# A two-layer diffusion trunk: rows scaled during the first modulation, column steps of two tiles together, one modulation job moved, transposes between the halves of the out-projection

## Chip, core and metric

The kernel runs on one core of one Trainium2 chip. The metric is the device time of one execution in microseconds (us); the time of a kernel is the median of several executions.

## What is computed

Two layers work on 512 tokens of 1024 values: 256 latent tokens (`x`) and 256 context tokens (`ctx`). Everything is fp32. Cut to what matters here:

```python
for l in range(2):
    mod, mod_c = silu(c) @ w_ada[l] + b_ada[l], silu(c_ctx) @ w_ada[l] + b_ada[l]   # 6 x 1024 values each
    sh1, sc1, gt1, sh2, sc2, gt2 = split(mod, 6)          # likewise for mod_c
    h = rms(x, n1_g) * (1 + sc1) + sh1                    # norm1, modulated; ctx likewise
    z = h @ w_in[l]                                       # 1024 x 2944, all heads at once
    o = [attention(z), neighbourhood_attention(z), retention(z)]
    x = x + gt1 * (head_norm(o) @ w_out[l])               # "merge" and out-projection
    h2 = rms(x, n2_g) * (1 + sc2) + sh2                   # norm2
    x = x + gt2 * moe(h2)                                 # router, top 2 of 16 experts
return rms(x, final_g)                                    # latent tokens only
```

The last layer needs the context tokens as keys and values only, so its out-projection and experts work on the 256 latent tokens.

## The kernel before

**Tiles.** The tokens are four tiles of 128 (0 and 1 latent, 2 and 3 context), held in `X`. `q_tiles(l)` is 4 in layer 0 and 2 in layer 1.

**Weights.** All weights pass through a ring of six slots of 2 MB (`ring`). SP issues the loads in the order of the list `STREAM`; the load of block b waits until block b-6 is used (semaphore `w_used`). One line issues them all, L460. Before the first block of layer 0's `w_in` SP waits until the five small loads of norm columns have landed (`in_cols`), and before the second block of layer 1's `w_in` until the expert rows have been gathered.

**Modulation jobs.** A layer's modulation vector is 12 jobs of 512 columns. A job is `ada_parts` on TensorE (eight products, 16 instructions at L545, into four row groups of a PSUM bank), a copy of that bank into the job's ring slot (L1350 on VectorE, or L1262 on ScalarE in the routing stage), `ada_total` on TensorE (L551, adds the groups and frees the slot), and `ada_biased` on VectorE, which adds the bias row. GpSimd then writes the result to `mod_scratch` in memory, from where it is read back in the form that a stage needs: as columns (`norm_cols`, L1951 to L1953) or spread over the partitions. Jobs 0 to 3 are the shift and scale of norm1 of layer 0; 4 and 5 its gate; 12 to 15 are shift and scale of norm1 of layer 1, and job 20 is part of layer 1's norm2 scale. Job 20 (`ADA_COMBINE`) has its place between the experts of layer 0 and `w_in` of layer 1. Jobs 12 and 13 (layer 0) and 21 (layer 1) run after the retention, before the out-projection (`ADA_MERGE`).

**Norm1.** For each tile: ScalarE takes the root of the mean square (L969, L971), VectorE scales the row (L1317, L1318), TensorE transposes it (L569, 8 transposes, which this text calls T), ScalarE and VectorE apply shift and scale per column to one half each (`cols_moved`, L999 and L1325), ScalarE rounds the result to `h_hi` (L1005) and VectorE forms the rest `h_lo` (L1284). The projection (L598 to L600, three products per tile and chunk of `w_in`, with the weights split in the same way at L1022 and L1284) starts with a pass over tiles 0 and 1, then one over tiles 2 and 3. In layer 1 the second pass needs 128 of the 512 columns. Before norm1 of layer 1, `combine` adds each tile's expert rows to `X` (L1170 on ScalarE; L1803 and twice L1284 on VectorE).

**Merge.** After the retention ScalarE squares the heads (L1244), VectorE sums them (`merge_sums`, L1521), ScalarE takes the root (L1252), and VectorE scales a tile's row (`merge_row`, L1528 and five L1284). TensorE transposes the rows, ScalarE and VectorE copy them out of PSUM (`rows_moved`, L989 and L1345; all sums must be done first, since the squares lie in the same buffer), and `out_projection` (L728) multiplies in two halves of 16 instructions per tile. VectorE adds each half to `X` (`x_update`, two L1284); half j of the out-projection waits for update j-2, since the banks are two. `x_update` of tile 0 waits for the write of `ADA_MERGE`'s jobs to `mod_scratch`, as it uses the buffer from which they are written.

**Routing and experts.** TensorE computes norm2's router products, modulation jobs 14 to 16, ranks, jobs 17 to 19, then the slot tokens (L760). GpSimd gathers the rows of the first tile, and TensorE transposes them (L769) and runs the experts (L795, L821, L836).

The order of the work on every engine is the order in which the code of its block is written; nothing reorders it.

## Time and profile before

| what | us |
|---|---|
| median of 3 runs | 1424.79 |
| the three runs | 1424.79, 1470.15, 1421.96 |
| the profiled execution | 1419.47 |
| its span, first to last instruction | 1417.7 |
| TensorE busy | 1155.7 (82%) |
| VectorE busy | 510.0 (36%) |
| ScalarE busy | 364.8 (26%) |

The profiled execution is the one that all rows below come from. Busy time of TensorE includes time at the lower clock; the mean granted clock was 0.896 of full speed. By position in the span: norm1 of layer 0 ends with the first product at 67.9 us, the out-projection of layer 0 runs from 371 to 429 us, the experts from 486 to 771 us, the projection of layer 1 starts at 815.5 us, its out-projection at 1063 us, its experts at 1136 us, and the output is written at the end.

### The profile page before, as it was taken

Reading aid. Unit: us, or ns where it says so; the run is one execution under the profiler, and the core shown is the slowest. Engines: PE = TensorE matmul, PEld = TensorE weight load, DVE = VectorE, ACT = ScalarE, POOL = GpSimd, SP = SyncE. Lnnn points to the kernel's source line nnn. Section 1 sums busy time; section 2 is a strip of 40 time slices with the busy share of each in tenths; the row PEclk is TensorE's granted clock in tenths of the full one; section 3 lists DMA queues with packets and bytes.
Section 4 is the critical chain, followed back from the end, with each engine's and each line's share of the span. In section 5 each row is a group of like instructions: output and inputs, shape, how many; then the busy total and the mean of one; then the engine's idle time right before and its main releaser. Section 6 shows DMA issues by size and latency. Waiting matters only on the chain.

```text
span 1417.7 us, 13888 instructions
## 1 busy us (share of the span) xinstructions
PE 1155.7 (82%) x5392; PEld 690.6 (49%) x5392; DVE 510.0 (36%) x1021; ACT 364.8 (26%) x700; POOL 118.9 (8%) x190
## 2 busy tenths in 40 slices
PE   2499999999699599999876189999978697787770
PEld 0178786666346255555322078876744332233320
DVE  1443465555645433433000563464443600000002
ACT  1242235453111123323000442244521010001001
POOL 1100012001101200000000100030001000000001
PEclk9799999999897799999999569999759599999995
DMA  9871337027705899999998911362014299999973
GB/s 327 293 224 60 119 110 232 1 73 262 260 31 212 331 361 347 342 352 366 428 429 336 344 52 61 119 198 100 16 40 180 91 386 427 427 428 428 427 309 119
DMA packets 73607, 341.91 MB, mean 241 GB/s; under 512 B 6420, under 2 KB 8499, under 8 KB 61244
## 3 DMA queue, kind: packets, MB, share of 16 engines
q1 hardware_dynamic: 55712, 284.18, 51.8%
q0 software_dynamic: 16960, 53.88, 10.7%
q10 hardware_dynamic: 864, 2.87, 0.6%
q8 instruction: 48, 0.79, 0.2%
q14 instruction: 23, 0.19, 0.0%
HBM read 326.07 MB, written 24.67 MB: 247 GB/s over the span
## 4 chain that ended last, share of the span: by engine, by line
PE 62%; DMA 19%; DVE 10%; ACT 3%; SPq 2%; issue 2%; POOL 0%; POOLq 0%; DVEq 0%; ACTq 0%
DMA sb_ring<-in_w_exp 16%; PE ps L795 16%; PE ps L728 6%; PE ps L598 5%; PE ps L599 5%; PE ps L600 5%; PE ps L661 3%; PE ps L702 3%; PE ps L636 3%; PE ps L685 2%; SPq L460 2%; DVE sb_r L1284 2%; PE ps L651 2%; DVE sb_z L1284 2%; PE ps L545 2%
## 5 line engine op out<-in xcount | busy, mean ns | idle before, releaser
L795 PE MATMUL ps<-sb_ring,sb_z 128*64 128x512 f32 (+2 forms) x1216 | 298.6, 630 | 42.4 <-DMA sb_ring<-in_w_exp 38.5
L795 PEld LDWEIGHTS ps<-sb_ring,sb_z 128*64 128x64 f32 (+2 forms) x1216 | 112.3, 147 | 211.2 <-issue 210.7
L598 PE MATMUL ps<-sb_win_hi,sb_h_hi 128*128 128x512 f32 (+3 forms) x368 | 143.6, 390 | 32.9 <-DVE sb_win_lo L1284 30.9
L599 PE MATMUL ps<-sb_win_lo,sb_h_hi 128*128 128x512 f32 (+3 forms) x368 | 141.9, 386 | 0.0
L600 PE MATMUL ps<-sb_win_hi,sb_h_lo 128*128 128x512 f32 (+3 forms) x368 | 141.6, 385 | 0.0
L1284 DVE TENSOR_TENSOR sb_win_lo<-sb_ring,sb_win_hi 128x512 fp32r<-128x512 f32 (+1 forms) x112 | 73.1, 672 | 121.8 <-ACT sb_win_hi L1022 121.8
L836 PE MATMUL ps<-sb_ring,sb_r 128*64 128x512 f32 (+1 forms) x480 | 91.5, 639 | 25.4 <-DMA sb_ring<-in_w_exp 25.4
L1022 ACT ACTIVATE sb_win_hi<-sb_ring 128x512 fp32r<-128x512 f32 (+1 forms) x112 | 66.8, 613 | 145.4 <-PE ps L600 145.4
L598 PEld LDWEIGHTS ps<-sb_win_hi,sb_h_hi 128*128 128x128 f32 x368 | 73.5, 200 | 48.9 <-issue 31.2
L1759 DVE COPY sb_z<-ps 128x512 f32<-128x512 f32 x20 | 13.8, 692 | 223.4 <-PE ps L836 212.5
L545 PE MATMUL ps<-sb_ring,sb_c_col 128*32 128x512 f32 x384 | 65.3, 751 | 34.0 <-DMA sb_ring<-in_w_ada 31.0
L728 PE MATMUL ps<-sb_ring,sb_transposed 128*128 128x512 f32 x192 | 83.4, 593 | 0.0
L599 PEld LDWEIGHTS ps<-sb_win_lo,sb_h_hi 128*128 128x128 f32 x368 | 73.7, 200 | 11.1
L600 PEld LDWEIGHTS ps<-sb_win_hi,sb_h_lo 128*128 128x128 f32 x368 | 73.5, 200 | 11.6
L1284 DVE TENSOR_TENSOR sb_z<-sb_z,ps 128x512 f32<-128x512 f32 (+2 forms) x22 | 14.3, 649 | 171.9 <-PE ps L795 171.8
L836 PEld LDWEIGHTS ps<-sb_ring,sb_r 128*64 128x64 f32 (+1 forms) x480 | 32.7, 134 | 82.7 <-issue 79.9
L1098 ACT ACTIVATE sb_z<-ps 128x512 f32<-128x512 f32 x20 | 11.9, 597 | 210.1 <-PE ps L769 210.1
L551 PE MATMUL ps<-sb_ring,sb_constants 128*2 128x512 f32 x48 | 30.0, 725 | 37.9 <-DVE sb_ring L1350 36.5
L728 PEld LDWEIGHTS ps<-sb_ring,sb_transposed 128*128 128x128 f32 x192 | 36.1, 190 | 43.7 <-issue 43.5
L1284 DVE TENSOR_TENSOR sb_w_lo<-sb_ring,sb_w_hi 128x512 fp32r<-128x512 f32 x64 | 41.9, 689 | 39.6 <-ACT sb_w_hi L1131 39.6
L661 PE MATMUL ps<-sb_z,sb_r 128*128 128x64 f32 x400 | 51.3, 268 | 0.1
L2042 POOL DMA_DIRECT2D y_scratch<-sb_z x20 | 10.9, 546 | 481.6 <-DVE sb_z L1759 481.6
(198 smaller groups left out, 1458.8 us busy)
## 6 DMA issues: line engine op xcount, KB each, us to landing
sb_ring<-in_w_exp SPq DMA_DIRECT2D x96, 2048.0 KB, 17.8
sb_ring<-in_w_ada SPq DMA_DIRECT2D x24, 2048.0 KB, 12.0
sb_ring<-in_w_in SPq DMA_DIRECT2D x10, 2048.0 KB, 17.9
y_scratch<-sb_z POOLq DMA_DIRECT2D x20, 512.0 KB, 10.9
sb_ring<-in_w_out SPq DMA_DIRECT2D x4, 2048.0 KB, 9.5
y_scratch<-in_zeros POOLq DMA_DIRECT2D x15, 512.0 KB, 14.9
sb_z<-mod_scratch POOLq DMA_DIRECT2D x10, 512.0 KB, 5.5
sb_ring<-in_w_in SPq DMA_DIRECT2D x2, 1536.0 KB, 7.0
```

Source lines behind the costliest of these rows:

```text
L545: last = mm(ps[j:j + 32, ada_bank(job, bank0), :], c_col[:, k, :], w[:, k, :], start=(k < 4), stop=(k >= 4))
L598: mm(o, x_hi, w_hi[:, lo:hi], start=(k == 0), stop=False)
L599: mm(o, x_hi, w_lo[:, lo:hi], start=False, stop=False)
L600: last = mm(o, x_lo, w_hi[:, lo:hi], start=False, stop=(k == KD - 1))
L636: last = mm(bank[:, 0:P * len(u["keys"])], q, k[:, P * u["keys"][0]:], start=True, stop=True)
L661: last = mm(ps[:, 4 + n % 2, 0:HD], R2[:, 1, (n % 2) * HALF + c * P:(n % 2) * HALF + (c + 1) * P], z[:, kt, u["v"]:u["v"] + HD], start=(c ...
L702: last = mm(ps[:, 7 - 2 * (head % 2), t * HD:(t + 1) * HD], w, z[:, kt, R_V + HD * r:R_V + HD * (r + 1)], start=(x == 0), stop=(x == len(p ...
L728: last = mm(ps[:, 6 + half, :], T[:, k, t * P:(t + 1) * P], w[:, k, :], start=(k == 0), stop=(k == KD - 1))
L795: last = mm(ps[at, m, :], xgT[n % 2][:, k, at], ring[:, blocks[half] % RING, k * F:(k + 1) * F], start=(k == 0), stop=(k == KD - 1))
L836: last = mm(ps[at, 2 + c, :], act_pair[n % 2][:, k, at], ring[:, blocks[half] % RING, k * D + c * HALF:k * D + (c + 1) * HALF], start=(k = ...
L1022: A(win_hi[:, u % WIN_UNITS, 0:c], ring[:, b % RING, k * c:(k + 1) * c], ACT.Copy).then_inc(win_rounded, 1)
L1284: return V.tensor_tensor(o, a, b, op)
```

## The change

Four things change.

1. **Norm1 of layer 0.** All four rows are squared and scaled early, tiles 2 and 3 in a buffer of their own (`norm_buf`), tiles 0 and 1 before the copies of the first modulation jobs. TensorE transposes tiles 0 and 1 between `ADA_START` and `ADA_NORM`. SP no longer waits for the norm columns before the first load of `w_in`.
2. **Norm1 of both layers.** `cols_moved` is split: the column steps of tiles 0 and 1 come first, then the two roundings (`cols_rounded`), then the two rests (`cols_rest`). In layer 1, `combine` of tiles 0 and 1 runs back to back, and `combine` of tiles 2 and 3 comes after the first four chunks of `w_in` are split.
3. **Job 20** moves from `ADA_COMBINE` to the end of `ADA_SLOTS` in the routing stage of layer 0, with its load, its write and its bias row.
4. **Merge.** VectorE copies `ADA_MERGE`'s parts before the sums. Row 0 is moved as soon as the sums are done, the out-projection starts with row 0 alone, and row t+1 is transposed between the two halves of tile t. The bias steps of `ADA_MERGE` come after row 1 is moved. Row 3 is scaled after `x_update` of tile 0.

The diff, cut to its core (eight columns of indentation removed):

```diff
...
 ADA_ROUTE = [range(14, 17), range(22, 23)]
-ADA_SLOTS = [range(17, 20), range(23, 24)]
-ROUTE_BANK = {14: 0, 15: 2, 16: 3, 17: 4, 18: 5, 19: 6, 22: 0, 23: 2}
-ADA_COMBINE = range(20, 21)
+ADA_SLOTS = [range(17, 21), range(23, 24)]
+ROUTE_BANK = {14: 0, 15: 2, 16: 3, 17: 4, 18: 5, 19: 6, 20: 1, 22: 0, 23: 2}
 _ada_first = [0] * (DEPTH * N_ADA)
...
 STREAM = [("ada", ADA_START), ("ada", ADA_NORM), ("win", 0), ("ada", ADA_RET), ("ada", ADA_MERGE[0]), ("wout", 0),
-  ("ada", ADA_ROUTE[0]), ("ada", ADA_SLOTS[0]), ("moe", 0), ("ada", ADA_COMBINE), ("win", 1),
+  ("ada", ADA_ROUTE[0]), ("ada", ADA_SLOTS[0]), ("moe", 0), ("win", 1),
   ("ada", ADA_MERGE[1]), ("wout", 1), ("ada", ADA_ROUTE[1]), ("ada", ADA_SLOTS[1]), ("moe", 1)]
...
         return Z[0:2, job * HALF:(job + 1) * HALF]
+    if job == 20:
+        return R1[0:2, 1, HALF:]
     if 16 <= job < 20:
...
     return R3[0:2, 1, (job % 2) * HALF:(job % 2 + 1) * HALF]
+
+def norm_buf(n):
+
+    return Z[:, 3072 + 1024 * n:4096 + 1024 * n] if n in (2, 3) else rowbuf[:, n % 2, :]
...
         for n in range(N_WIN):
-            if l == 0 and n == 0:
-                sp.wait_ge(in_cols, 16 * 5)
             if l and n == 1:
...
         overflow(sp, l, ov_tile, lambda: sp.wait_ge(w_used, MOE0[l] + N_MOE))
-        if l == 0:
-            ada(ADA_COMBINE)
...
             pe.wait_ge(rowT_dve, n - 1)
-        src = rowbuf[:, n % 2, :].rearrange("p (c k) -> p k c", k=KD)
+        src = norm_buf(n).rearrange("p (c k) -> p k c", k=KD)
         for half in range(2):
...
         first = ROWS_BEFORE[l, "norm1"]
-        rows_transposed(first)
-        rows_transposed(first + 1)
-        pe.wait_ge(ada_ev, (ADA_COMBINE if l else ADA_NORM)[-1] + 1)
+        if l:
+            rows_transposed(first)
+            rows_transposed(first + 1)
+        else:
+            pe.wait_ge(ada_ev, ADA_NORM[-1] + 1)
         job = PROJ_BEFORE[l]
...
-    def out_projection(l, t):
+    def out_projection(l, t, between):
         n = ROWS_BEFORE[l, "merge"] + t
...
             w = ring[:, b % RING, :].rearrange("p (k c) -> p k c", k=KD)
+            if half:
+                between()
             for k in range(KD):
...
     ada(ADA_START)
+    rows_transposed(0)
+    rows_transposed(1)
     ada(ADA_NORM)
...
         nq = q_tiles(l)
-        if l:
-            ada(ADA_COMBINE)
         projection(l)
...
         retention(l)
-        ada(ADA_MERGE[l])
+        for job in ADA_MERGE[l]:
+            ada_parts(job)
         if l == 0:
             pe.wait_ge(ada_ev, ADA_RET[-1] + 1)
-        for t in range(2):
-            rows_transposed(ROWS_BEFORE[l, "merge"] + t)
+        for job in ADA_MERGE[l]:
+            ada_total(job)
+        rows_transposed(ROWS_BEFORE[l, "merge"])
         for t in range(nq):
-            out_projection(l, t)
-            if t + 2 < nq:
-                rows_transposed(ROWS_BEFORE[l, "merge"] + t + 2)
+            out_projection(l, t, lambda: rows_transposed(ROWS_BEFORE[l, "merge"] + t + 1) if t + 1 < nq else None)
             if nq > 2 and t == 2:
...
             act.wait_ge(moe_x, sum(q_tiles(m) for m in range(l - 1)) + t + 1)
-        if n >= 2:
+        if n >= NT:
             act.wait_ge(rowT_mm, 2 * (n - 1))
-        if what == "norm1" and t >= 2:
+        if what == "norm1" and l and t >= 2:
             act.wait_ge(h_split, NT * l + t - 1)
...
             act.wait_ge(h2_out[n % 2], h2_stored(n, n % 2))
-        square_sqrt(X[:, t, :], rowbuf[:, n % 2, :], k)
+        square_sqrt(X[:, t, :], norm_buf(n), k)
...
+    def cols_rounded(l, t):
+        n = ROWS_BEFORE[l, "norm1"] + t
+        row = rowbuf[:, n % 2, :].rearrange("p (k c) -> p k c", k=KD)
         act.wait_ge(rowT_act, n + 1)
...
         norm_stat(l, "norm1", 1)
-        cols_moved(l, 0)
         if l:
             combine(0, (2,))
-        norm_stat(l, "norm1", 2)
+        else:
+            norm_stat(l, "norm1", 2)
+            norm_stat(l, "norm1", 3)
+        cols_moved(l, 0)
         cols_moved(l, 1)
+        cols_rounded(l, 0)
+        cols_rounded(l, 1)
         act.wait_ge(w_used, win_block(l, 0))
...
         if l:
+            norm_stat(l, "norm1", 2)
             combine(0, (3,))
-        norm_stat(l, "norm1", 3)
+            norm_stat(l, "norm1", 3)
         win_rounds(l, 0, range(WIN_UNITS, KD))
-        cols_moved(l, 2)
-        cols_moved(l, 3)
+        for t in (2, 3):
+            cols_moved(l, t)
+            cols_rounded(l, t)
         if l == 0:
...
         link(V.reciprocal(rstd[:, k:k + 1], rstd[:, k:k + 1]))
-        V.tensor_scalar(rowbuf[:, n % 2, :], X[:, t, :], rstd[:, k:k + 1], None, ALU.mult).then_inc(row_ready, 1)
+        V.tensor_scalar(norm_buf(n), X[:, t, :], rstd[:, k:k + 1], None, ALU.mult).then_inc(row_ready, 1)
...
+    def cols_rest(l, t):
+        row = rowbuf[:, (ROWS_BEFORE[l, "norm1"] + t) % 2, :].rearrange("p (k c) -> p k c", k=KD)
         dve.wait_ge(h_round, NT * l + t + 1)
...
         else:
-            dve.wait_ge(in_brow[job % 2], 16 * row_uses(18 + job % 2 if 14 <= job < 20 else job))
+            dve.wait_ge(in_brow[job % 2], 16 * row_uses(20 - job % 2 if 14 <= job <= 20 else job))
         dve.wait_ge(w_used, ADA_BLOCK[job] + 1)
...
     link(V.tensor_scalar(lg[:, 2, :], acc, 256.0, None, ALU.mult))
+    scaled_row(0, 0)
+    scaled_row(0, 1)
     ada_moved(ADA_START)
...
         if l == 0:
-            ada_moved(ADA_NORM)
-            scaled_row(l, 0)
-            scaled_row(l, 1)
-            norm_cols(0)
+            scaled_row(l, 2)
+            scaled_row(l, 3)
             dve.wait_ge(in_tables, 16)
...
             link(V.tensor_scalar(qk_gain[:, :, 0, :], qk_gain[:, :, 0, :], HD ** -0.5, None, ALU.mult))
+            ada_parts_kept(ADA_NORM[0])
+            ada_biased(ADA_NORM[0])
+            ada_parts_kept(ADA_NORM[1])
+            norm_cols(0)
         else:
             combine(0, (0,))
-            ada_moved(ADA_COMBINE)
-            dve.wait_ge(mod_out[ADA_COMBINE[-1] % 2], 16 * row_uses(ADA_COMBINE[-1]))
-            norm_cols(1)
             combine(0, (1,))
...
             scaled_row(l, 1)
-        for t in range(NT):
+            dve.wait_ge(mod_out[0], 16 * row_uses(20))
+            dve.wait_ge(mod_out[1], 16 * row_uses(19))
+            norm_cols(1)
+        cols_moved(l, 0)
+        if l == 0:
+            ada_biased(ADA_NORM[1])
+        cols_moved(l, 1)
+        if l:
+            dve.wait_ge(*full(win_block(l, 0)))
+        cols_rest(l, 0)
+        cols_rest(l, 1)
+        win_rests(l, 0, range(WIN_UNITS))
+        if l:
+            combine(0, (2,))
+            scaled_row(l, 2)
+            combine(0, (3,))
+            scaled_row(l, 3)
+        win_rests(l, 0, range(WIN_UNITS, KD))
+        for t in (2, 3):
             cols_moved(l, t)
-            if t == 1:
-                win_rests(l, 0, range(WIN_UNITS))
-            if t + 2 < NT:
-                if l:
-                    combine(0, (t + 2,))
-                scaled_row(l, t + 2)
-            if t == 1:
-                win_rests(l, 0, range(WIN_UNITS, KD))
+            cols_rest(l, t)
         projection(l)
...
         n2 = ROWS_BEFORE[l, "norm2"]
+        for job in ADA_MERGE[l]:
+            ada_parts_kept(job)
         merge_sums(l, 0)
...
             merge_sums(l, t)
+        dve.wait_ge(mg_ss, sum(q_tiles(m) for m in range(l)) + nq)
+        rows_moved(n, 0)
         merge_row(l, 1)
-        ada_moved(ADA_MERGE[l])
-        rows_moved(n, 0)
         rows_moved(n + 1, 1)
-        for t in range(2, nq):
-            merge_row(l, t)
+        for job in ADA_MERGE[l]:
+            ada_biased(job)
+        if nq > 2:
+            merge_row(l, 2)
         dve.wait_ge(in_gate, 32 * (2 * l + 1))
...
         if nq > 2:
+            merge_row(l, 3)
             rows_moved(n + 2, 2)
...
             row_out(job)
-        for job in (18, 19) if l == 0 else (22, 23):
+        for job in (19, 20) if l == 0 else (22, 23):
             pool.wait_ge(mod_out[job % 2], 16 * row_uses(job))
         if l == 0:
-            brow(ADA_COMBINE[0])
             norm_cols(1)
...
                                         ).then_inc(yg_in[t], 16)
-        if l == 0:
-            modulation_out(ADA_COMBINE)
-        else:
+        if l:
             dma(R3[:, 0, :], bcast(g["final_g"])).then_inc(fin_in, 16)
...
         pool.wait_ge(fin_ready, t + 1)
...
```

In the listings below, `sb_r` is one of the buffers r1 to r3, and a row ending in x8 stands for eight instructions.

VectorE in norm1 of layer 0, before: from the bias step of job 5 to the first chunks of `w_in`.

```order
L1317 RECIPROCAL sb_row_rstd<-sb_row_rstd 128x1
L1318 TENSOR_SCALAR sb_r<-sb_x,sb_row_rstd 128x1024
L1317 RECIPROCAL sb_row_rstd<-sb_row_rstd 128x1
L1318 TENSOR_SCALAR sb_r<-sb_x,sb_row_rstd 128x1024
L1307 SCALAR_TENSOR_TENSOR sb_norm_cols<-sb_norm_cols 128x8
L1309 SCALAR_TENSOR_TENSOR sb_norm_cols<-sb_norm_cols 128x8
L1842 TENSOR_SCALAR sb_qk_gain<-sb_qk_gain 128x2x64
L1325 TENSOR_SCALAR sb_r<-ps,sb_norm_cols 128x128 x4
L1284 TENSOR_TENSOR sb_h_lo<-sb_r,sb_h_hi 128x8x128
...
L1325 TENSOR_SCALAR sb_r<-ps,sb_norm_cols 128x128 x4
L1284 TENSOR_TENSOR sb_h_lo<-sb_r,sb_h_hi 128x8x128
L1284 TENSOR_TENSOR sb_win_lo<-sb_ring,sb_win_hi 128x512 x4
```

And now, from the first scaled row of the kernel on:

```order
L1331 RECIPROCAL sb_row_rstd<-sb_row_rstd 128x1
L1332 TENSOR_SCALAR sb_r<-sb_x,sb_row_rstd 128x1024
L1331 RECIPROCAL sb_row_rstd<-sb_row_rstd 128x1
L1332 TENSOR_SCALAR sb_r<-sb_x,sb_row_rstd 128x1024
L1366 COPY sb_ring<-ps 128x512 x2
...
L1366 COPY sb_ring<-ps 128x512
L1321 SCALAR_TENSOR_TENSOR sb_norm_cols<-sb_norm_cols 128x8
L1323 SCALAR_TENSOR_TENSOR sb_norm_cols<-sb_norm_cols 128x8
L1339 TENSOR_SCALAR sb_r<-ps,sb_norm_cols 128x128 x4
L1298 TENSOR_TENSOR sb_z<-ps,sb_z 2x512
```

The two scaled rows stand before the modulation copies (L1366), and two column groups of four (L1339) come before any rest.

VectorE at the start of layer 1, before: from `combine` of tile 0 to the rest of tile 0.

```order
L1803 SCALAR_TENSOR_TENSOR sb_z<-sb_z,sb_route_w 128x1024
L1284 TENSOR_TENSOR sb_z<-sb_z 128x1024
L1284 TENSOR_TENSOR sb_x<-sb_x,sb_z 128x1024
L1350 COPY sb_ring<-ps 128x512
L1284 TENSOR_TENSOR sb_r<-ps,sb_r 2x512
L1307 SCALAR_TENSOR_TENSOR sb_norm_cols<-sb_norm_cols 128x8
L1309 SCALAR_TENSOR_TENSOR sb_norm_cols<-sb_norm_cols 128x8
L1803 SCALAR_TENSOR_TENSOR sb_z<-sb_z,sb_route_w 128x1024
L1284 TENSOR_TENSOR sb_z<-sb_z 128x1024
L1284 TENSOR_TENSOR sb_x<-sb_x,sb_z 128x1024
L1317 RECIPROCAL sb_row_rstd<-sb_row_rstd 128x1
L1318 TENSOR_SCALAR sb_r<-sb_x,sb_row_rstd 128x1024
```

And now, from `combine` of tile 1 on:

```order
L1819 SCALAR_TENSOR_TENSOR sb_z<-sb_z,sb_route_w 128x1024
L1298 TENSOR_TENSOR sb_z<-sb_z 128x1024
L1298 TENSOR_TENSOR sb_x<-sb_x,sb_z 128x1024
L1331 RECIPROCAL sb_row_rstd<-sb_row_rstd 128x1
L1332 TENSOR_SCALAR sb_r<-sb_x,sb_row_rstd 128x1024
L1331 RECIPROCAL sb_row_rstd<-sb_row_rstd 128x1
L1332 TENSOR_SCALAR sb_r<-sb_x,sb_row_rstd 128x1024
L1321 SCALAR_TENSOR_TENSOR sb_norm_cols<-sb_norm_cols 128x8
L1323 SCALAR_TENSOR_TENSOR sb_norm_cols<-sb_norm_cols 128x8
L1339 TENSOR_SCALAR sb_r<-ps,sb_norm_cols 128x128 x8
L1298 TENSOR_TENSOR sb_h_lo<-sb_r,sb_h_hi 128x8x128 x2
L1298 TENSOR_TENSOR sb_win_lo<-sb_ring,sb_win_hi 128x512 x4
```

The copy and the bias step of job 20 that stood between `combine` of tile 0 and of tile 1 are gone, and the norm columns come after both scaled rows.

TensorE around the start of the out-projection of layer 0, before:

```order
L545 MATMUL ps<-sb_ring,sb_c_col 32x512 x16
L551 MATMUL ps<-sb_ring,sb_constants 2x512 x2
L569 MATMUL ps<-sb_constants,sb_r 128x128 x16
L728 MATMUL ps<-sb_ring,sb_transposed 128x512 x16
L569 MATMUL ps<-sb_constants,sb_r 128x128 x8
L728 MATMUL ps<-sb_ring,sb_transposed 128x512 x16
L569 MATMUL ps<-sb_constants,sb_r 128x128 x8
```

And now:

```order
L546 MATMUL ps<-sb_ring,sb_c_col 32x512 x16
L552 MATMUL ps<-sb_ring,sb_constants 2x512 x2
L570 MATMUL ps<-sb_constants,sb_r 128x128 x8
L733 MATMUL ps<-sb_ring,sb_transposed 128x512 x8
L570 MATMUL ps<-sb_constants,sb_r 128x128 x8
L733 MATMUL ps<-sb_ring,sb_transposed 128x512 x16
L570 MATMUL ps<-sb_constants,sb_r 128x128 x8
```

One group of eight transposes stands before the first half (L733, eight products as 16 instructions over a half), and the next one behind that half.

## Rows read from the trace of the kernel before

**Rows 1.** The page, part 4: the chain that ended last, share of the span.
```profile
PE 62%; DMA 19%; DVE 10%; ACT 3%; SPq 2%; issue 2%; POOL 0%; POOLq 0%; DVEq 0%; ACTq 0%
```

**Rows 2.** Timeline, norm1 of layer 0: start us, us, engine, line, operation, [idle before].
```profile
49.12 0.56 POOL L1951 DMA_DIRECT2D sb_norm_cols<-mod_scratch  x1 [4.04 <-DMA mod_scratch<-sb_z]
53.08 45.56 SPq L460 DMA_DIRECT2D sb_ring<-in_w_in  x6
57.02 1.51 ACT L999 ACTIVATE sb_r<-ps,sb_norm_cols 128x128 f32<-128x128 f32 x4 [34.02 <-PE ps L569]
65.89 1.23 DVE L1284 TENSOR_TENSOR sb_h_lo<-sb_r,sb_h_hi 128x1024 fp32r<-128x1024 f32 x1 [1.18 <-ACT sb_h_hi L1005]
67.86 0.77 PE L598 MATMUL ps<-sb_win_hi,sb_h_hi 128*128 128x512 f32 x1 [10.06 <-DVE sb_win_lo L1284]
```

**Rows 3.** DMA issues up to 130 us: KB each, median us from issue to landing.
```profile
sb_norm_cols<-mod_scratch POOLq DMA_DIRECT2D x4, 4.0 KB, 2.1
mod_scratch<-sb_z POOLq DMA_DIRECT2D x1, 8.0 KB, 5.2
```

**Rows 4.** All transfers to and from `mod_scratch` in the span.
```profile
DMA to landing us min/median/max: 1.6/5.7/14.5
```

**Rows 5.** Timeline, merge of layer 0.
```profile
349.72 3.99 PE L545 MATMUL ps<-sb_ring,sb_c_col 128*32 128x512 f32 x29
351.16 1.22 DVE L1521 TENSOR_REDUCE sb_head_ss<-sb_transposed 128x16 f32<-128x1024 f32 x1
357.57 2.34 DVE L1521 TENSOR_REDUCE sb_head_ss<-sb_transposed 128x16 f32<-128x1024 f32 x2
360.29 1.22 DVE L1521 TENSOR_REDUCE sb_head_ss<-sb_transposed 128x16 f32<-128x1024 f32 x1 [0.38 <-ACT sb_transposed L1244]
365.82 3.57 PE L551 MATMUL ps<-sb_ring,sb_constants 128*2 128x512 f32 x4 [12.11 <-DVE sb_ring L1350]
368.77 0.52 POOL L1940 DMA_DIRECT2D mod_scratch<-sb_r  x1 [7.49 <-DVE sb_r L1284]
371.32 3.24 PE L728 MATMUL ps<-sb_ring,sb_transposed 128*128 128x512 f32 x7
375.47 0.53 POOL L1940 DMA_DIRECT2D mod_scratch<-sb_r  x1 [6.18 <-DMA mod_scratch<-sb_r]
381.10 0.69 DVE L1284 TENSOR_TENSOR sb_r<-ps,sb_r 128x512 f32<-128x512 f32 x1 [1.66 <-DMA mod_scratch<-sb_r]
```

**Rows 6.** Windows: us, busy of PE, PEld, DVE, ACT, POOL, then PEclk, DMA share, GB/s.
```profile
365.00:370.00 5.00, 4.18 (x10) 1.02 (x11) 2.54 (x5) 0.00 (x0) 0.52 (x1) 0.56 0.23 59
375.00:380.00 5.00, 5.00 (x13) 2.13 (x13) 4.22 (x8) 0.00 (x0) 0.53 (x1) 1.00 1.04 376
```

**Rows 7.** Timeline, end of the routing stage of layer 0.
```profile
468.15 1.96 PE L760 MATMUL ps<-sb_transposed 128*128 128x21 f32 x16 [1.72 <-DVE sb_transposed L1284]
482.88 1.94 PE L769 MATMUL ps<-sb_constants,sb_z 128*128 128x128 f32 x8 [12.77 <-DMA sb_z<-h_scratch,sb_r]
```

**Rows 8.** What SP's queue waited for in the span: us in total, times, longest.
```profile
SPq L460 <- PE ps L795: 324.0, 38, 21.2
```

**Rows 9.** Timeline, from the experts of layer 0 to the projection of layer 1.
```profile
788.64 0.68 DVE L1350 COPY sb_ring<-ps 128x512 f32<-128x512 f32 x1
793.97 0.17 DVE L1307 SCALAR_TENSOR_TENSOR sb_norm_cols<-sb_norm_cols 128x8 f32<-128x8 f32 x1 [1.94 <-DMA mod_scratch<-sb_r]
815.53 0.76 PE L598 MATMUL ps<-sb_win_hi,sb_h_hi 128*128 128x512 f32 x1 [12.88 <-DVE sb_win_lo L1284]
831.97 1.23 DVE L1284 TENSOR_TENSOR sb_h_lo<-sb_r,sb_h_hi 128x1024 fp32r<-128x1024 f32 x1 [1.18 <-ACT sb_h_hi L1005]
```

**Rows 10.** Window in the projection of layer 1, columns as above.
```profile
834.00:850.00 16.00, 15.70 (x61) 14.37 (x62) 7.15 (x11) 5.05 (x9) 0.00 (x0) 0.50 0.26 85
```

**Rows 11.** Timeline, merge of layer 1.
```profile
1044.68 3.64 PE L545 MATMUL ps<-sb_ring,sb_c_col 128*32 128x512 f32 x16
1063.39 2.81 PE L728 MATMUL ps<-sb_ring,sb_transposed 128*128 128x512 f32 x6
```

## The prediction

> **What bounds the kernel now.** I read the chain of waits first: TensorE makes up 62% of it, DMA 19% and VectorE 10% [rows 1]. The VectorE share is what this change can reach, since it lies where TensorE has nothing to do. The timelines show four such places: before the first product of layer 0 (TensorE idle 10.1 us, [rows 2]), before the out-projection of layer 0 (12.1 us idle, [rows 5]), before the projection of layer 1 (12.9 us idle, [rows 9]) and the same merge in layer 1 [rows 11]. Between them TensorE or the expert weights set the pace. A gain in front of the experts is not lost there: SP's loads wait for slots that L795 frees, 324 us in all [rows 8], so the ring is full when the experts begin, and the whole block starts earlier or later with them. Times below are positions in the one profiled execution (1419.47 us, span 1417.7).
>
> **Norm1 of layer 0.** The norm columns are the gate. GpSimd waited 4.0 us for the write of jobs 0 to 3 and issued the first column load at 49.12, about 4.5 us after the write; SP's wait ended at 53.08, when all five had landed [rows 2]. VectorE was then still busy with jobs 4 and 5 and rows 0 and 1, so the column steps began at 57.02. The scaled rows and both transposes now lie ahead of that, in time in which VectorE and TensorE wait for the loads of the jobs; they cost nothing, and without that cover they cost a part of the 3.9 us between 53.08 and 57.02 again. What is new is that `w_in` streams while the column loads are under way. Two prices stand in the trace for a small transfer: 2.1 us for a column load with SP held back, 5.2 us for the write of jobs 4 and 5 with `w_in` streaming [rows 3]. I take 5.2, as it is the one made under the same traffic: the write lands 0.7 us later (49.8), the last of five loads is issued 2.7 us behind (five issues of 0.55) and lands at 57.7. From there: 0.35 for the two steps on the columns, twice 1.51 for the column steps on ScalarE [rows 2], twice about 1.1 for the roundings (VectorE waited 1.18 for one), 1.23 for the second rest, 0.7 for the first chunk's (a pass over 512 columns, as the 0.68 of [rows 9]), and some 0.15 of handing over: 7.65, so the first product starts at 65.4 instead of 67.9: **-2.5**. With columns at 53.1 it would be -7.1. The chain of tiles 2 and 3 behind pass one keeps its shape, so its stall stays and everything shifts.
> The Trainium skill (DMA: Bandwidth & Descriptors, section "Issuing engines are not separate DMA queues") says that transfers issued by different engines run on the same 16 DMA engines and interleave. It speaks against taking SP's wait away; by it the term is the one with 5.2, without it the one with 2.1.
>
> **Merge of layer 0.** TensorE's parts of jobs 12 and 13 end at 353.7, and VectorE's copies (0.68 each, [rows 9]) at 354.4. Only then come the sums, which began at 351.16: that is 3.2 lost at once. From the start of sum 0 to that of sum 1 it took 6.4 us, of which 1 was a table load on ScalarE that is now over in time; so sum 1 starts at about 359.8. Three sums with their pause take 3.9 (357.57 to 361.5), then root and move 0.9: the out-projection starts at 364.7 instead of 371.3: -6.6 [rows 5]. Three things give back. One transpose group more lies inside the out-projection (two ahead of it and three inside become one and four; L769's eight took 1.94 at the half level [rows 7], so 1.0 at the full one): +1.0. The clock: from 365 to 370 it was 0.56 on average [rows 6], and the modulation totals and transposes took that slow stretch. Now TensorE is idle in front of the transposes and again behind them, so the slow stretch falls on products that need twice their time: about 3.7 us at the half level, +1.8. Last, `x_update`: bias steps come after row 1 is moved, at about 375; the first write is issued near 375.8 instead of 368.77. Before, the first write cost 6.7 us until the next issue and the second 5.6 until 381.10 [rows 5], while the DMA engines were 1.04 busy [rows 6] with the ring blocks that the two totals had freed. The totals now run at 355, so those loads are over by about 367, and I take 2.1 + 0.5 a write: 381, plus 1.4 for the update of the first half. TensorE wants it at 381.3: +1.2. Sum: **-2.6**. With both writes as slow as before, the update comes at 389.5, TensorE stands for 8.2 us, and the term is +4.4.
> The Trainium skill (TensorE: Matmul & The Clock Gate, part 1) says that half clock is the default and that sustained activity releases it. By that rule the 1.8 is real, and it stands against the change; without it the term would be -4.4.
>
> **Job 20 in the routing stage.** TensorE waited 1.7 us before the slot tokens [rows 7]. It now has 16 instructions more (29 took 3.99, so 2.2) and a total of 0.6: **+1.1** (between 0, if the gap grows with VectorE, and 2.8). Its load goes ahead of the experts': one block of 2 MB, hidden, since the first tile waits for its gather until 482.88 [rows 7] and the ring is full later. The seventh bias step, one bias load and one write on GpSimd lie under the same gather. At the end of the experts, TensorE's parts of job 20 lay in the wait for the y rows: nothing gained.
>
> **Start of layer 1.** The trigger is the gathered row of tile 0. The copy of job 20 began at 788.64, and the two steps on the columns, right before `combine` of tile 1, began at 793.97 and take 0.3 [rows 9]: 5.6 us, in which VectorE mostly waited for TensorE, the bias step and the write. All of it goes. The other steps are the same: four `combine` groups, four rows, four column steps and rests. Walking them in the new order, the first pass starts at 803 instead of 815.5, but its second half stands until tile 3 is scaled (817.7), since both late `combine` groups now come before chunks 4 to 7. The last rest ends at 827.7 instead of 833.2 [rows 9]: **-5.5** for the start of the second pass. Then the clock. Before, TensorE stood still at that point, and from 834 to 850 it ran at the half level while busy [rows 10]. Now the first pass ends about 1 us before the second can start, so the second starts at the full level. It holds only narrow products, and I expect the level to be lost again: **-1.5**, between 0 and -8 (16 us at half the clock).
>
> **Merge of layer 1.** Parts end at 1048.3 [rows 11], copy 0.7, sum 0 to sum 1 5.4, sum 1.2, root and move 1.0: the out-projection starts at 1057 instead of 1063.4. Less 1.0 for the transposes inside and 1.7 for the clock: **-3.7**. Its single write is out of the way by 1070, before tile 1 needs it.
>
> **Sum.** -2.5 -2.6 +1.1 -7.0 -3.7 = -14.7: 1404.8 for an execution like the profiled one. The two lower of the three timed runs are 1421.96 and 1424.79; with the profiled one they make a mean 2.6 above it, which I add: **1407.4**.
>
> **The rivals.**
> *More is gained.* The columns land almost as fast as before (-7.1), or the clock holds through the second pass of layer 1 (-8): 1402.8 or 1400.9, both 1396.3. For it: four column loads took 2.1 each. Against it: that was measured with SP held back. Chance 0.19.
> *The write gate.* The merge writes stay slow, as their 5.6 and 6.7 were no matter of load alone: +7 in layer 0, 1414.4. For it: the median of all transfers on that tensor is 5.7 us [rows 4]. Chance 0.20.
> *The merge gives nothing.* The stretch behind the out-projection waits for VectorE's norm2 rows, which do not move, in both layers: 6.3 back, 1413.7; or the projection of layer 1 is bound by its later loads and 7.0 goes back: 1414.4. Chance 0.07.
> *Slower: the columns come late.* One transfer on `mod_scratch` took 14.5 us [rows 4]. If write and loads do so in the stream of `w_in`, the write (issued near 44.6) lands at 59.1, the last load at 76.3, the first product is at 84 and layer 0 starts 16.1 late instead of 2.5 early: 1426. It decides from columns at 72.4 on, 14.7 later than I take. Against it: 5.2 under that traffic. Chance 0.04.
>
> **How the numbers follow.** Forecast 1407.4 with 0.50. Its own bounds (the columns by 2 us either way, the clock terms, the spread of 3 us among runs) give 1402 to 1413. The range that leaves out 2 in 10 takes in the write gate and most of the gaining cases: 1398 to 1417. A difference under 2% (28 us) is about what a measurement of this kernel can't tell from none. No case reaches 2% downward save both gains with more beside: faster 0.02; slower 0.01; within 2% 0.97.
>
> **What will show it.** The first product of layer 0 at about 65.4 and the column steps at 58; the last rest before the second pass of layer 1 some 39 us behind `combine` of tile 0 instead of 44.5, and the clock in that pass; the first product of both out-projections 6.5 us earlier against the end of the retention, at the half clock; tile 1 of layer 0's out-projection behind a stand of 1 us, not 8; slot tokens 1 us later against the ranks. The prediction is wrong if the column loads take 2 or 14 us, if the writes of jobs 12 and 13 take 6 us in a quiet queue, or if the experts do not shift with what is before them.

## The result

The changed kernel took 1404.73, 1404.77, 1405.41 and 1445.09 us, a median of 1405.09, where 1407.4 (1398 to 1417) was predicted. The four runs of the kernel before beside it were 1421.96, 1424.79, 1470.15 and 1490.69, a median of 1447.47. Some executions of every kernel run 3 to 9% long at a lower granted clock; comparisons and intervals leave them out, as do the times listed under the experiments, and where such a long execution is the one that was profiled, its profile is read only where it runs as the others do. So compared, the changed kernel takes **0.9871 of the time before, 95% interval 0.9842 to 0.9899**, which is 18.4 us less (1404.73 to 1405.41 against 1421.96 and 1424.79). The forecast was 1407.4 against 1422.1, 14.7 less and a ratio of 0.9897. The profiled execution went from 1419.47 to 1404.77, which is -14.7 and the sum that was predicted; the terms behind that sum are another matter, since several were off and cancelled.

The page of the changed kernel, its chain of waits [rows 1] and the group of the out-projection:

```profile
PE 63%; DMA 20%; DVE 9%; ACT 2%; issue 2%; SPq 1%; POOL 0%; POOLq 0%; DVEq 0%; ACTq 0%
L733 PE MATMUL ps<-sb_ring,sb_transposed 128*128 128x512 f32 x192 | 89.4, 624 | 4.0 <-ACT sb_transposed L994 3.7
```

The shares hardly move: one point of VectorE's went. To see where the time went, one has to follow one event after the other in both traces. In the table a negative number means that the changed kernel is ahead at this point; "this stretch" is what the stretch up to this point did alone, and the last column is what was predicted for it. The end of an out-projection or of a pass is taken as the start of the TensorE work right behind it.

| event | before | after | ahead | this stretch | predicted |
|---|---|---|---|---|---|
| first product of layer 0 | 67.86 | 62.94 | -4.9 | -4.9 | -2.5 |
| retention of layer 0 | 305.14 | 298.28 | -6.9 | -1.9 | 0 |
| first out-projection | 371.32 | 357.71 | -13.6 | -6.75 | -6.6 |
| end of that out-projection | 429.55 | 420.29 | -9.3 | +4.35 | +4.0 |
| first tile of the experts | 482.88 | 474.71 | -8.2 | +1.1 | +1.1 |
| first gathered row | 783.66 | 777.60 | -6.1 | +2.1 | 0 |
| last rest before pass two, layer 1 | 831.97 | 819.33 | -12.6 | -6.6 | -5.5 |
| end of the third pass of layer 1 | 869.93 | 855.69 | -14.2 | -1.6 | -1.5 |
| parts of job 21 | 1044.68 | 1031.88 | -12.8 | +1.4 | 0 |
| end of out-projection, layer 1 | 1091.50 | 1076.12 | -15.4 | -2.6 | -3.7 |
| end of the span | 1417.7 | 1402.6 | -15.1 | +0.3 | 0 |

**Norm1 of layer 0 after the change**, the rows that answer to [rows 2] and [rows 3] (timeline, then DMA issues: KB each, median us to landing):

```profile
42.88 0.67 POOL L2023 DMA_DIRECT2D mod_scratch<-sb_z  x1 [26.53 <-DVE sb_z L1298]
48.20 0.56 POOL L1984 DMA_DIRECT2D sb_norm_cols<-mod_scratch  x1 [4.64 <-DMA mod_scratch<-sb_z]
55.67 0.17 DVE L1321 SCALAR_TENSOR_TENSOR sb_norm_cols<-sb_norm_cols 128x8 f32<-128x8 f32 x1 [0.95 <-DMA sb_norm_cols<-in_norm_g]
62.94 0.77 PE L601 MATMUL ps<-sb_win_hi,sb_h_hi 128*128 128x512 f32 x1 [7.15 <-DVE sb_win_lo L1298]
```
```profile
sb_norm_cols<-mod_scratch POOLq DMA_DIRECT2D x4, 4.0 KB, 5.0
sb_norm_cols<-in_norm_g POOLq DMA_DIRECT2D x1, 4.0 KB, 5.3
```

The columns are now what VectorE waits for, and each of their loads takes 5.0 us instead of 2.1 in the stream of `w_in`, as assumed. But they are there at 55.6, not at 57.7, for the write before them was issued at 42.88 and not at 44.57. In the kernel before, the products of the job ahead of that write took 3.56 us, where the changed kernel's took 1.92 (38.06 us):

```profile
38.12 3.56 PE L545 MATMUL ps<-sb_ring,sb_c_col 128*32 128x512 f32 x16 [2.69 <-DMA sb_ring<-in_w_ada]
44.57 0.52 POOL L1990 DMA_DIRECT2D mod_scratch<-sb_z  x1 [28.31 <-DVE sb_z L1284]
```

**Merge of layer 0 after the change** [rows 5], with the windows that answer to [rows 6]:

```profile
353.03 1.84 PE L570 MATMUL ps<-sb_constants,sb_r 128*128 128x128 f32 x8 [4.33 <-DVE sb_r L1298]
357.71 10.02 PE L733 MATMUL ps<-sb_ring,sb_transposed 128*128 128x512 f32 x16 [2.84 <-ACT sb_transposed L994]
368.44 7.03 PE L733 MATMUL ps<-sb_ring,sb_transposed 128*128 128x512 f32 x16
372.08 0.53 POOL L1973 DMA_DIRECT2D mod_scratch<-sb_r  x1 [1.34 <-DMA mod_scratch<-sb_r]
375.76 7.11 PE L733 MATMUL ps<-sb_ring,sb_transposed 128*128 128x512 f32 x16 [0.29 <-DVE sb_x L1298]
```
```profile
355.00:360.00 5.00, 2.29 (x3) 1.18 (x4) 4.45 (x8) 1.57 (x5) 0.00 (x0) 0.50 1.05 404
360.00:365.00 5.00, 5.00 (x9) 1.93 (x8) 1.17 (x2) 0.00 (x0) 0.00 (x0) 0.64 0.98 367
370.00:375.00 5.00, 5.00 (x13) 2.09 (x11) 4.79 (x9) 0.00 (x0) 1.05 (x2) 1.00 0.01 2
```

The first half of an out-projection takes 10.0 us, the second 7.0: the 1.2 GHz level (0.50) stands over its start, after 4.3 and 2.8 us in which TensorE stood still. The update that the third half waits for comes almost in time (0.29 us of standing), since GpSimd got the first of the two writes through in about 1.9 us where it had taken 6.7: the DMA engines are idle there (share 0.01, 1.04 before).

**Start of layer 1 after the change**, the rows that answer to [rows 9] and [rows 10]:

```profile
788.79 0.16 DVE L1321 SCALAR_TENSOR_TENSOR sb_norm_cols<-sb_norm_cols 128x8 f32<-128x8 f32 x1
810.82 1.97 PE L570 MATMUL ps<-sb_constants,sb_r 128*128 128x128 f32 x8 [5.31 <-DVE sb_r L1332]
819.33 1.22 DVE L1298 TENSOR_TENSOR sb_h_lo<-sb_r,sb_h_hi 128x1024 fp32r<-128x1024 f32 x1 [1.19 <-ACT sb_h_hi L1013]
821.30 0.44 PE L601 MATMUL ps<-sb_win_hi,sb_h_hi 128*128 128x128 f32 x1 [2.35 <-DVE sb_win_lo L1298]
821.30:832.00 10.70, 10.47 (x48) 10.28 (x48) 6.50 (x10) 4.67 (x9) 0.00 (x0) 0.50 0.00 0
```

VectorE no longer waits for the columns. But the second pass runs at 0.50 from its first product to its last, 10.7 us for 48 products of 128 columns, just as before.

**Merge of layer 1** [rows 11]:

```profile
1041.78 1.97 PE L570 MATMUL ps<-sb_constants,sb_r 128*128 128x128 f32 x8 [4.33 <-DVE sb_r L1298]
1044.65 9.58 PE L733 MATMUL ps<-sb_ring,sb_transposed 128*128 128x512 f32 x16 [0.90 <-ACT sb_transposed L994]
```

Ahead of it, the end of layer 1's retention runs at 0.50 in both kernels, though TensorE is busy all the time; first the kernel before, then the changed one:

```profile
1020.00:1045.00 25.00, 25.00 (x92) 20.99 (x94) 6.97 (x12) 5.16 (x12) 1.06 (x2) 0.50 0.12 43
1006.00:1032.00 26.00, 26.00 (x95) 21.91 (x98) 6.97 (x12) 5.52 (x13) 1.06 (x2) 0.50 0.12 41
```

The retention of layer 0 was granted 1.00 from 320 to 340 us in the kernel before. No run here tried to change this.

### The profile page after: what moved, and what is told of

It reads as the page before. It is cut to its first block, busy times and chain, and to the rows that moved or that the text cites. A ratio compares the mean times of both kernels' runs of the same rounds, so it can differ in the third digit from the quotient of the medians.

```text
span 1402.6 us, 13890 instructions
## 1 busy us (share of the span) xinstructions
PE 1155.5 (82%) x5392; PEld 692.4 (49%) x5392; DVE 508.4 (36%) x1020; ACT 364.5 (26%) x701; POOL 118.9 (8%) x190
## 4 chain that ended last, share of the span: by engine, by line
PE 63%; DMA 20%; DVE 9%; ACT 2%; issue 2%; SPq 1%; POOL 0%; POOLq 0%; DVEq 0%; ACTq 0%
DMA sb_ring<-in_w_exp 16%; PE ps L800 16%; PE ps L733 6%; PE ps L601 5%; PE ps L602 5%; PE ps L603 5%; PE ps L664 3%; PE ps L705 3%; PE ps L639 3%; PE ps L688 3%; PE ps L546 2%; PE ps L654 2%; DVE sb_r L1298 2%; DVE sb_z L1298 2%; SPq L465 1%
## 5 line engine op out<-in xcount | busy, mean ns | idle before, releaser
L733 PE MATMUL ps<-sb_ring,sb_transposed 128*128 128x512 f32 x192 | 89.4, 624 | 4.0 <-ACT sb_transposed L994 3.7
L733 PEld LDWEIGHTS ps<-sb_ring,sb_transposed 128*128 128x128 f32 x192 | 37.9, 201 | 51.0 <-issue 46.5
L570 PE MATMUL ps<-sb_constants,sb_r 128*128 128x128 f32 x144 | 25.7, 339 | 42.4 <-DVE sb_r L1332 27.9
## 6 DMA issues: line engine op xcount, KB each, us to landing
y_scratch<-in_zeros POOLq DMA_DIRECT2D x15, 512.0 KB, 14.7
```

Source lines behind the costliest of these rows:

```text
L733: last = mm(ps[:, 6 + half, :], T[:, k, t * P:(t + 1) * P], w[:, k, :], start=(k == 0), stop=(k == KD - 1))
```

## The experiments

The changed kernel, run a second time beside some of them, is the measure for differences of a few microseconds:

> The changed kernel once more, beside the others on one chip, for the differences of a few us between them: 1404.7 to 1405.4, and 0.987 of the kernel before.

It took 1405.40, 1405.66, 1405.66 and, once, 1399.38; ratio 0.9882 (0.9859 to 0.9904). So the level of 1405 repeats within 0.5 us, with an execution now and then that is 6 us faster. That one was granted more of the clock (0.902 against 0.896 to 0.898).

### Are small transfers slow because of the stream? (norm1 of layer 0)

```diff
                 for n in range(N_WIN):
+                    if l == 0 and n == 0:
+                        sp.wait_ge(in_cols, 16 * 5)
```

> The changed kernel with one wait put back: SyncE holds the first load of w_in of layer 0 until the five column loads have landed, as the kernel before did. Theory (small transfers wait behind the stream of w_in): the five column loads take about 2.1 us each again instead of 5.0 to 5.3 and the last lands near 51.6 instead of 55.6; w_in's first block is then issued there and lands near 57.5; the first product of the projection starts near 59.3 instead of 62.9; about 1401.2 us, 3.6 less than the changed kernel. Rival 1 (their landing time is a matter of the tensor, not of the stream): the columns stay at 5 us each, w_in then starts 17 us later and lands near 61, the first product is near 64 or later: 1406 or more. Rival 2 (w_in becomes the bound): first product earlier, but TensorE waits for the later blocks in the passes behind, and nothing is left of it: 1405.

One time counts, 1403.36, where 1401.2 was expected. The profile is read over its first 65 us only (the write of jobs 0 to 3 is issued at 42.59, as in the others). DMA issues from 45 to 58 us, then the timeline:

```profile
sb_norm_cols<-mod_scratch POOLq DMA_DIRECT2D x4, 4.0 KB, 1.9
```
```profile
60.52 2.19 ACT L1032 ACTIVATE sb_win_hi<-sb_ring 128x512 fp32r<-128x512 f32 x4 [2.96 <-DMA sb_ring<-in_w_in]
62.02 0.77 PE L603 MATMUL ps<-sb_win_hi,sb_h_hi 128*128 128x512 f32 x1 [8.36 <-DVE sb_win_lo L1300]
```

The landing time followed the stream: 1.9 us with SyncE held, 5.0 without, for the same loads of the same tensor. Rival 1 falls. But ScalarE then waited 2.96 us for the first block of `w_in`, so of 3.2 us that the columns gained, the first product kept 0.9. The gain was over-estimated, as the first block landed near 60.5 and not 57.5. The bound of -7.1 in the prediction could thus not be had by the wait alone.

The compromise holds the second block instead of the first:

```diff
+                    if l == 0 and n == 1:
+                        sp.wait_ge(in_cols, 16 * 5)
```

> The changed kernel, with SyncE holding the second block of w_in of layer 0 (not the first) until the five column loads have landed. Theory (small transfers wait behind the stream, and putting the whole wait back gained the columns 3.1 us but lost 2.5 of them to the first block, which landed too late): the first block goes ahead of the columns, the queues are quiet from about 51.5 on, the columns land near 52.5 to 53 instead of 55.6 and the first product starts near 60.0 instead of 62.9: about 1402, 2.7 under the changed kernel. Rival (the column loads are issued from 48.2 to 50.3, still under the first block, and the last one gains nothing): 55.6, 62.9 and 1404.7.

1402.34, 1403.72, 1404.15, 1405.42 and 1405.54; ratio 0.9872 (0.9853 to 0.9892). In its profile, read up to 62 us, the loads took 3.7 us in the median, the columns were there at 54.37 and the first product started at 61.64: 1.3 us earlier than in the changed kernel, half of what was expected. The timed runs agree with about 1 us, but their spread is as large as the effect.

### What is the merge worth?

The merge of both layers put back into the changed kernel, and the reverse, the merge alone put into the kernel before:

```diff
-                for job in ADA_MERGE[l]:
-                    ada_parts(job)
+                ada(ADA_MERGE[l])
                 ...
-                rows_transposed(ROWS_BEFORE[l, "merge"])
+                for t in range(2):
+                    rows_transposed(ROWS_BEFORE[l, "merge"] + t)
```

> The changed kernel with the merge of both layers as before: the parts of jobs 12, 13 and 21 added behind both transposes, both rows transposed ahead of the first out-projection, no transposes between its halves. Theory: the merge's part of the gain goes and nothing else. The two traces put it at 2.4 us in layer 0 and 2.7 in layer 1, so this takes about 5.1 us more than the changed kernel, 1409.9, with out-projections of 6.9 us a half at the full clock. Rival (the -6.3 of the prediction, the difference being chance in the clock): 1411. Rival (the merge gives nothing, since the cold first out-projection and the later end give all back): 1405.

1409.69 and 1409.80: 4.3 to 5.1 over the changed kernel, against 5.1 expected from the traces and 6.3 in the prediction. It fits the traces; that the merge gives nothing is out.

> The kernel before with only the merge of the change (parts of jobs 12, 13 and 21 added ahead of the sums, the second row's transposes and all later ones between the halves of the out-projections). Theory: the merge gives by itself what it gave within the change, 2.4 us in layer 0 and 2.7 in layer 1: about 5.1 under the kernel before, 1414.4 beside its profiled 1419.5; and the write of jobs 0 to 3 is issued near 44.6 us, as in the kernel before, since the early transposes that all kernels with the change have are missing here (they issued it at 42.5 to 42.9). Rival 1 (the merge needs the other parts to pay): 1417 or more. Rival 2 (the 1.7 us of that write are chance in the clock, not the change): the write is issued at 42.5 to 43 here too, and the kernel comes out near 1412.7.

1412.40, 1412.50 and 1418.30 beside 1421.48 to 1423.08; ratio 0.9931 (0.9907 to 0.9955), so 9.8 us by the middle, and an interval that holds everything from 6 to 13. Not settled to a microsecond, but the merge pays without the other parts, and rival 1 falls. Rival 2 holds in both its points, the early write and a time near 1412.7. Its profile (the execution of 1418.30) shows two things:

```profile
42.77 0.51 POOL L1997 DMA_DIRECT2D mod_scratch<-sb_z  x1 [26.53 <-DVE sb_z L1286]
67.71 0.77 PE L598 MATMUL ps<-sb_win_hi,sb_h_hi 128*128 128x512 f32 x1 [10.07 <-DVE sb_win_lo L1286]
759.91 9.98 PE L838 MATMUL ps<-sb_ring,sb_r 128*64 128x512 f32 x32 [2.41 <-DMA sb_ring<-in_w_exp]
801.03 3.68 PE L569 MATMUL ps<-sb_constants,sb_r 128*128 128x128 f32 x16 [9.90 <-DVE sb_r L1320]
```

First, its start is that of the kernel before, and yet the write of jobs 0 to 3 goes out at 42.77. Of the twelve profiles taken with the change or parts of it, ten have it between 42.5 and 42.9 and two at 43.7 and 44.0; the 44.57 that the prediction was read from is the latest of all. The early write does nothing for the old start: its first product comes at 67.71 all the same (67.86), for there VectorE, not the columns, is late. In the new start the columns are the gate, so the changed kernel gets the 1.7 us. Second, it was 3.8 us ahead of the kernel before when the last product of the experts began (759.91 for 763.73) and lost that: this product before the gathered rows took 9.98 us at the lower level (7.09 in the kernel before), and the path from the gathered row to the transposes of layer 1 grew by 2.2.

### Order or job 20? (start of layer 1)

The order of layer 1 put back, job 20 left where the change put it:

```diff
                     combine(0, (0,))
-                    combine(0, (1,))
-                    scaled_row(l, 0)
-                    scaled_row(l, 1)
                     ...
                     norm_cols(1)
+                    combine(0, (1,))
+                    scaled_row(l, 0)
+                    scaled_row(l, 1)
```

(and each tile's column steps, rounding and rest before those of the next).

> The changed kernel with the start of layer 1 in the order of before: columns ahead of the second combination, then column steps, rounding and rest of each tile before the next; job 20 stays where the change put it. Theory: the order is worth the 6.6 us by which the first rest of the last tile came earlier against its surroundings, and perhaps the 1.6 us behind it: 1411.4 to 1413. Rival (job 20's place did it, as it was the wait for its columns that held the chain): 1405 to 1406.

One time counts, that of the profiled execution: 1406.02. The theory that went with it, that the order is worth 6.6, falls; the rival holds.

```profile
780.09 1.28 DVE L1823 SCALAR_TENSOR_TENSOR sb_z<-sb_z,sb_route_w 128x1024 f32<-128x1024 f32 x1 [13.24 <-ACT sb_z L1178]
784.08 1.28 DVE L1823 SCALAR_TENSOR_TENSOR sb_z<-sb_z,sb_route_w 128x1024 f32<-128x1024 f32 x1
821.86 1.23 DVE L1302 TENSOR_TENSOR sb_h_lo<-sb_r,sb_h_hi 128x1024 fp32r<-128x1024 f32 x1 [1.18 <-ACT sb_h_hi L1013]
```

From the start of the first combination to that of the last rest it took 47.05 us before, 41.77 here and 40.47 in the changed kernel: job 20 leaving this place is worth 5.3, the order 1.3. The second combination now follows the first by 4.0 us, where it was 9.3 before. The reverse confirms it; the new order stays and job 20 goes back behind the experts:

```diff
+                if l:
+                    ada(ADA_COMBINE)
                 projection(l)
                 ...
                     scaled_row(l, 1)
+                    ada_moved(ADA_COMBINE)
+                    dve.wait_ge(mod_out[ADA_COMBINE[-1] % 2], 16 * row_uses(ADA_COMBINE[-1]))
                     norm_cols(1)
```

> The changed kernel with job 20 back behind the experts of layer 0, where the kernel before had it, while layer 1 keeps the new order. Theory (the start of layer 1 gained because VectorE no longer moves job 20 there, and not by the new order, which by itself was worth about 1): its copy, total, bias step and write now come after both scaled rows and hold back the columns by the same 5.3 to 5.6 us; the routing stage gets 0.8 to 1.1 back: 1409 to 1410. Rival (the new order has enough work ahead of the columns to hide the parts of job 20): 1404 to 1406.

1411.57, 1411.78, 1412.44, 1412.61 and 1416.36; ratio 0.9941 (0.9917 to 0.9966): but for the last, 6 to 8 over the changed kernel and more than the 1409 to 1410 expected.

```profile
791.86 0.68 DVE L1300 TENSOR_TENSOR sb_r<-ps,sb_r 2x512 f32<-2x512 f32 x1 [2.03 <-PE ps L553]
797.61 0.17 DVE L1323 SCALAR_TENSOR_TENSOR sb_norm_cols<-sb_norm_cols 128x8 f32<-128x8 f32 x1 [5.07 <-DMA mod_scratch<-sb_r]
```

The steps on the columns come 8.8 us later than in the changed kernel (788.79), after a wait for the write of 5.07 us, where it was 1.94 in the kernel before [rows 9]: the DMA engines are at a share of 1.05 from 792 to 798 us, where they were at 0.25 from 791 to 794 in the kernel before. From the first combination to the last rest it takes 48.6 us (779.22 to 827.86), 8.2 more than in the changed kernel; of that 3.1 are the slower write and the remaining 5.1 are again the job's place. The 0.8 to 1.1 us expected back in the routing stage did not come. The slot tokens did start earlier (38.6 us behind the end of the out-projection as in the kernel before, 39.4 in the changed one), but they came behind a wait of 1.71 us and took 3.30 us instead of 1.96, so that the stage as a whole took 54.8 us for 54.4.

### The clock: products that nobody reads

TensorE is given something to do where it stood still, 128x512 products of a constant into a bank that nobody reads. First ahead of both out-projections:

```diff
+                for _ in range(5):
+                    mm(ps[:, 4, :], ident, C[:, CONST["lag"][0]:CONST["lag"][0] + HALF], start=True, stop=True)
                 rows_transposed(ROWS_BEFORE[l, "merge"])
+                for _ in range(3):
+                    mm(ps[:, 4, :], ident, C[:, CONST["lag"][0]:CONST["lag"][0] + HALF], start=True, stop=True)
```

> The changed kernel with eight products that nobody reads (128 x 512, f32) on an idle TensorE ahead of the first out-projection of each layer, five before and three behind the first row's transposes. Theory (cold clock): the first half of out-projection took 10.0 us in layer 0 and 9.6 in layer 1 where a half at the full clock takes 6.9; kept busy, TensorE is granted 1.00 by then, so 2 to 3 us go in each layer: 1399 to 1401. Rival 1 (the products last longer than the gap they fill and delay the first half): 1405 to 1409. Rival 2 (the end of the merge is bound by the rows of the later tiles, so an earlier first half is given back): 1405.

1401.66, 1402.06 and 1404.55, which is less of a gain than the 1399 to 1401 expected.

```profile
357.31 7.13 PE L733 MATMUL ps<-sb_ring,sb_transposed 128*128 128x512 f32 x16 [0.94 <-ACT sb_transposed L998]
1041.73 7.03 PE L733 MATMUL ps<-sb_ring,sb_transposed 128*128 128x512 f32 x16
355.00:360.00 5.00, 4.06 (x11) 1.55 (x10) 4.62 (x7) 1.17 (x4) 0.00 (x0) 1.00 1.04 388
```

Both first halves take 7.1 us, at 1.00. In layer 0 that is 2.9 us for nothing, as the half starts when it did (11.0 us after the totals in both); in layer 1 the half took 2.55 less, but started 0.7 later. Of these 4.7 us the runs show 3 at best; where the rest went was not found. So the first out-projection of each layer pays 2.6 to 2.9 us for the time in which TensorE stood ahead of it, and the merge of layer 0 is worth 5.3 without that, where the prediction put 4.4.

Then at the start of layer 1, in both gaps of TensorE (five ahead of the last tile's transposes, two ahead of the second pass), and in the second gap alone:

```diff
                         if i == 0 and k == KD // 2:
                             rows_transposed(first + 2)
+                            if l:
+                                for _ in range(5):
+                                    mm(ps[:, 0, :], ident, ...)
                             rows_transposed(first + 3)
...
+                    if l and i == 1:
+                        for _ in range(2):
+                            mm(ps[:, 0, :], ident, ...)
```

> The changed kernel with products that nobody reads (128 x 512, f32) in two gaps of TensorE at the start of layer 1: five ahead of the transposes of the last tile (idle 5.3 us) and two ahead of the second pass (idle 2.4 us). Theory 1 (the second pass runs at the half level because TensorE stood still ahead of it): it takes 8 to 9 us instead of 10.8 and 2 us go: 1402.7. Theory 2 (the pass is narrow products, 128 columns, and is granted the half level whatever ran before): the granted clock falls to 0.50 within it all the same, 10 us, 1404 to 1405. Rival (the products delay the transposes or the pass): 1406.

1398.37, 1398.47, 1398.71, 1400.17 and 1405.47; ratio 0.9847 (0.9812 to 0.9883). The gain is 6 to 7 us by the medians (1398.71, and 1405.53 for the changed kernel beside it), three times what theory 1 expected, and one execution of five shows none of it.

```profile
815.00:820.00 5.00, 3.43 (x12) 1.84 (x10) 3.82 (x7) 3.76 (x8) 0.00 (x0) 1.00 0.00 0
820.50:826.00 5.50, 5.43 (x48) 5.43 (x48) 5.46 (x9) 4.42 (x8) 0.00 (x0) 1.00 0.00 0
```

> The changed kernel with only the two products that nobody reads ahead of the second pass of layer 1, and none in the 5.3 us gap ahead of the last tile's transposes. If the gap right ahead of the pass (2.4 us) is what takes the clock away, the pass keeps the full level and this is as fast as with both: 1398 to 1399. If the longer gap (5.3 us, some 10 us ahead of the pass) does it, the pass runs at the half level: 1404 to 1405.

1398.12, 1398.23, 1399.29 and 1400.57; ratio 0.9841 (0.9818 to 0.9863).

```profile
811.80 1.97 PE L570 MATMUL ps<-sb_constants,sb_r 128*128 128x128 f32 x8 [5.30 <-DVE sb_r L1337]
820.89 1.88 PE L593 MATMUL ps<-sb_constants 128*128 128x512 f32 x4
822.70:828.40 5.70, 5.40 (x50) 5.28 (x48) 5.51 (x10) 4.68 (x8) 0.00 (x0) 1.00 0.00 0
```

In both profiles the narrow pass keeps 2.4 GHz throughout: 5.5 us instead of 10.7. So narrow products do not lose the level whatever ran before, as theory 2 has it. Two products of 1.9 us ahead of the pass are enough for the whole gain, 6 us.

What takes the level away is not settled by this. With both places filled TensorE still stands 2.14 us ahead of the pass, and with the second alone filled it still stands 5.30 us (up to 811.80, the pass starting at 822.3), and the level is kept both times. But three other profiles show a pass that starts at the full level behind a wait and loses it on the way, with TensorE at work all the time. These are the kernel with the old order (a wait of 2.53 us, windows below), the merge alone (2.51 us, 0.98 in the first 1.5 us and 0.50 behind them) and job 20 put back (1.56 us, 1.00 in the first 1.2 us and 0.51 behind them):

```profile
823.80:825.30 1.50, 1.46 (x13) 1.50 (x14) 1.50 (x3) 0.68 (x2) 0.00 (x0) 0.99 0.00 0
825.30:833.00 7.70, 7.70 (x37) 7.53 (x36) 4.79 (x8) 3.84 (x7) 0.00 (x0) 0.50 0.00 0
```

There the pass took 9.2 to 9.3 us: the full level at its start is worth 1.4 to 1.5, and what the prediction says of the pass, that it starts at the full level and loses it again, happened in these kernels and not in the changed one. The reverse was seen too. In the profile of the kernel that holds the second block (mean granted clock 0.856), with waits of 5.30 and 2.43 us and no added product, the pass ran at 1.00 for all of its 5.5 us. So the added products make the full level usual; neither the waits nor the narrow products decide it alone.

### All of it together

The products at all these places, and the second block of `w_in` held:

> The changed kernel with what has paid so far put together: the products that nobody reads ahead of both out-projections and in the two gaps at the start of layer 1, and the second block of w_in held until the columns have landed. If the gains add (3.1 for the first, 6.4 for the second by their profiled executions, 1 for the third): 1394 to 1395, 0.980 to 0.981 of the kernel before. Rival (the clock that the first gives is had already in the executions in which the second pays, so that they overlap): 1397 to 1398.

1391.73, 1392.03, 1392.79 and 1401.67; ratio 0.9814 (0.9751 to 0.9877). Three of four runs are 12 to 14 us below the changed kernel's usual 1404.7 to 1405.7 and 27 to 37 below those of the kernel before beside them (1419.59 to 1428.41); this version beats both. The three are 1 to 3 us better than 1394 to 1395, so the gains add and the rival falls; why they come to 13 us instead of 10.5 is not known. The fourth was granted less of the clock (0.907 against 0.912 to 0.915), and the profile (mean granted clock 0.879) has the second pass start at 2.4 GHz and lose the level within it, 0.92 up to 820 us and 0.50 behind: even with all the products the level can be lost.

## Why the prediction was right in part, and where it was wrong

**Right:** the direction, the places, and the size as a sum, which is in part luck (below). The out-projections start earlier by what was worked out (6.75 against 6.6; 5.9 against 6.4), the stretch with job 20 in the routing stage took 1.1 more, the experts shift with what is before them but for 2 us, the ratio of 0.9871 has the forecast's 0.9897 inside its interval.

**Norm1 of layer 0, -2.5, was -4.9.** The step that failed is "the write lands 0.7 us later (49.8)". The landing itself was priced well (5.0 to 5.3 against 5.2), and choosing the row made under the same traffic over the 2.1 was right: with SyncE's wait back the loads took 1.9. But it was added to a write issued at 44.57, a late one by chance of the clock in the stage of the jobs: one execution was taken for the kernel's time. Ten of twelve later profiles issue it near 42.7, the one with the old start among them. So the write landed at 48.2, 0.9 earlier than in the kernel before and 1.6 earlier than worked out. The last of the five loads was issued 2.1 behind it and not 2.7, and what follows on the columns took 7.3, where 7.65 were worked out: the first product came 2.5 before the 65.4. The Trainium skill (DMA: Bandwidth & Descriptors, section "Issuing engines are not separate DMA queues") says that transfers of different engines interleave on the same DMA engines; the 1.9 against 5.0 us agree.

**Merge of layer 0, -2.6, was -2.4, out of terms that were off both ways.** The step that failed is "about 3.7 us at the half level, +1.8": the first half at the half level cost 2.9 (10.02 us for 7.13 with products ahead of it). The 3.7 were taken from [rows 6], where TensorE worked without a break from 365.82 on. Now it stood still twice, 4.33 and 2.84 us, and the half level lasted 5.9 us into the first half, from 357.7 to 363.6 (0.64 from 360 to 365). The gate of `x_update` cost 0.3, not 1.2: a write in the quiet queue took 1.9 us to the next issue, not 2.6. The write gate did not come up: the writes took 6.7 and 5.6 us at a DMA share of 1.04 and 1.9 at 0.01.

**Merge of layer 1, -3.7, was -2.6.** Its start came 0.5 later than worked out, and its first half took 2.55 more than at the full level (9.58 for 7.03), where 1.7 were taken. It is the same term mis-sized as in layer 0.

**Start of layer 1, -5.5 and -1.5, was -6.6 and -1.6.** That job 20's 5.6 us all go is confirmed from both sides (5.3 when it leaves, and 5.1 beside a slower write when it is put back). The order was worked out as nothing and gave 1.3. The second term has the right size for the wrong reason, and the step that failed is "so the second starts at the full level". TensorE stood 2.35 us ahead of the pass and not about 1, and the pass took 10.7 us at 0.50 from its first product on, as before. Nothing came from it, and the 1.6 lie in the pass behind it (23.6 us for 25.2), where the full level came back after 2.5 us instead of 5.8. The bound of -8 named for it is real: 6 of it were had with two products.

**Not in the sum at all** were three differences. 1.9 us were won ahead of the retention of layer 0: the clock from 300 to 305 us was 0.66 in the kernel before, a modulation job took 3.14 us there for 1.92, and from 300 to 340 us it was 0.96 in both profiles with the old start and 1.00 in those of the changed kernels. 2.1 were lost from the first tile of the experts to the gathered rows (the last product 8.60 for 7.09, and the first tile 1.2 longer). 1.4 were lost in the retention of layer 1, whose clock fell a little earlier. The first and the third need not belong to the change, as the kernel with the old order has neither in full (0.83 from 290 to 300 us, and 174.9 us from the end of the third pass to the parts of job 21, where it was 174.8 before and 176.2 in the changed kernel). The second may: the stretch took 300.8 us in the one profile of the kernel before, and 302.4 to 303.7 in eight others, that of the changed kernel among them. Whether that profile was short by chance or the experts lose 2 us when they start earlier is open.

Together the three cost 1.6 us and the last stretch 0.3, and the terms gave 2.3 more than worked out (2.4 and 1.2 more in norm1 of layers 0 and 1, 0.2 and 1.1 less in the merges). The two nearly cancel, and that the sum met the profiled time to 0.1 us is luck: the parts are not surer than about 2 us each, and executions differ by such steps among themselves (1399.38 and 1405.66 of one kernel). The 2.6 us added to come from the profiled execution to the timed ones were not there in the changed kernel, which took 1404.73 to 1405.41 beside 1404.77.

The Trainium skill (TensorE: Matmul & The Clock Gate, part 1) has half clock as the default, released by sustained activity. The trace agrees for the first halves: 10.0 and 9.6 us after standing still, 7.1 and 7.0 with products ahead. It agrees only in part for the narrow pass: products ahead of it kept the level (5.5 us for 10.7), but 10.5 us of its own work did not release it, nor did 26 us without a break at the end of layer 1's retention.

**Left open:** the merge alone was measured with an interval of 7 us. Why a few executions of the changed kernel run at 1399.4 was not seen, since none of them was profiled. That they keep the level in the second pass of layer 1 is an argument, from the like size of the gain and from the one profile without added products that has such a pass. What decides the level there is open as well.

**The rivals.** More gained fell (the second pass was not at the full level, and the column loads did not take 2.1 us). The write gate fell, as 0.29 us of standing is left of it. That the merge gives nothing fell with the 4.3 to 5.1 us that its removal cost. The late columns fell with the 5.0 to 5.3.

## What to carry to other kernels

When a wait is shortened, look at what TensorE does in the time that is left: a gap ahead of a short stage can cost as much at the half clock (5.2 us for a pass of 5.5) as the wait that was removed, and two products that nobody reads gave it back in most executions here. Take the start of a chain from several executions, or from what it waits for, and not from one trace. A job that is queued on VectorE between two steps of the critical chain costs its whole round trip through the other engines, and a new order of the steps does not hide it; moving it to a stage with cover does.

## What was not expected

A pass of 48 products of 128 columns ran at 0.50 from end to end, and at 1.00 when 1.9 us of wide products stood ahead of it; in three other profiles it began at the full level and lost it after 1.2 to 1.5 us. The same 4 KB loads took 1.9 to 2.1 us in quiet queues and 5.0 in a stream of 2 MB blocks (378 GB/s in all from 45 to 58 us), and 3.7 with the second block held back. The last expert product ahead of the gathered rows took between 7.1 and 10.0 us with the same code: 7.09 behind a wait of 2.50 us (job 20 put back), 9.98 behind one of 2.41 (the merge alone).
